# Meta rows stacked in one product, sample retention on column groups, four banks late in the first projection

### What is the reference?

```python
xn = rmsnorm(h, norm1_g)
z = einsum('btd,de->bte', xn, w_in)        # split into rq, rk, rv, rg, fq, fk, fv, ff, ga, gb
rq, rk = rotary(rq, pos), rotary(rk, pos) * RET_QK_DIM ** -0.5     # 4 heads of 128
# retention of a chunk, per head
scores = einsum('bhnd,bhmd->bhnm', q, k) * decay
y = einsum('bhnm,bhmv->bhnv', scores, v) + einsum('bhnd,bhdv->bhnv', q * exp(lg * (n + 1)), state)
new_state = exp(lg * c_len) * state + einsum('bhmd,bhmv->bhdv', k * exp(lg * (c_len - 1 - n)), v)
ret_o = silu(rg) * groupnorm(y) * gn_g
fox_o = softmax(fq @ fk.T * scale + cq - ck, causal) @ fv          # 8 heads of 128
m = sigmoid(ga) * (ret_o @ w_ret_out) + sigmoid(gb) * (fox_o @ w_fox_out)
h = h + m @ w_o
y = h + relu(rmsnorm(h) @ w_ff1) ** 2 @ w_ff2
```

### Which lines change?

Four things are done. In `kx`, only the 16 meta rows of the few block are used (the samples' weights there are zero), and the three products of their high and low parts are stacked on partitions 0, 32 and 64 of one product of 80 rows, the padding between them zeroed. The samples' part of the retention of each head leaves `ret_out` and is done for all four heads after the last one, each head writing a group of 32 rows of one bank, with padded operands; statistics, norm and transposes of the sample rows then run on 128 rows once. The last five blocks of the first projection use four banks in turn instead of two. In the first four chunks of the first projection, the high by high products of the four blocks are issued ahead of the products that need a low part.

```diff
 SC_BANKS = OUT - SC
+ROW_PARTS = (0, 32, 64)
...
-    rqg = place(100.8125, "rqT_decayed", [P, RH, MINE])
-    scT = place(102.875, "ret_scores_T", [P, 2, P + OWN_S])
+    rqg = place(100.8125, "rqT_decayed", [P, RH, P])
+    scT = place(102.875, "ret_scores_T", [P, 2, P])
+    scTs = place(117.0625, "ret_scores_T_sample", [FEW, RH, QUAD])
+    rqgs = place(117.5625, "rqT_decayed_sample", [P, RH, QUAD])
     kw_own = place(104, "k_end_rows", [P, RH * P])
...
@@ -480,13 +486,21 @@
         b = i % (NB - 1)
         return rtx[0:m, 2, b:b + 1] if b < OTHERS else x_root(B_FEW, m)
 
+    def again_rows(b):
+
+        return P if b < B_FEW else NM
+
+    def stacked(x):
+
+        return slice(ROW_PARTS[x], ROW_PARTS[x] + NM)
+
     def few_parts(n, c0, c1):
 
         return dense(n)[0:FEW, c0:c1], dense(n)[FEW_LO:FEW_LO + FEW, c0:c1]
 
     def dense(n):
 
-        return ps[:, (SC + n if n < FIRST else DENSE + n % 2), :]
+        return ps[:, (SC + n if n < FIRST else DENSE + n % (FIRST if n < N_RK + NB else 2)), :]
 
     def turn(g):
         return ps[:, TURN + g % 2, :]
...
@@ -639,6 +653,7 @@
 
             gaps = xf[:].rearrange("p k (x c) -> p k x c", x=2)[:, :, :, FEW:]
             nc.gpsimd.memset(gaps.bitcast(F32), 0.0).then_inc(pool_ok, 1)
+            nc.gpsimd.memset(kxr_hi[:, B_FEW, :].bitcast(F32), 0.0).then_inc(kxz_ok, 1)
 
             pool.wait_ge(xT_in[0], 16)
             for b in range(NB):
...
@@ -738,8 +756,10 @@
                 return nc.tensor.matmul(out, a_hi, b_hi, start=False, stop=last)
 
             def dense_free(n):
-                if n >= FIRST + 2:
+                if n >= N_RK + NB:
                     wait_dense_read(pe, n - 2)
+                elif n >= 2 * FIRST:
+                    wait_dense_read(pe, n - FIRST)
 
             def turn_free(g):
                 if g >= 2:
...
@@ -772,11 +792,20 @@
                 nc.tensor.matmul(ps[:, DENSE, 0:P], ones[:], ones[:], start=True, stop=True)
 
             for k in range(KC):
+                wh, wl = part(w_hi, U_RK + k // 4, 4)[:, k % 4, :], part(w_lo, U_RK + k // 4, 4)[:, k % 4, :]
+                if k < FIRST:
+                    pe.wait_ge(w_hi_ok, k + 1)
+                    pe.wait_ge(x1_hi_ok, k + 1)
+                    for b in range(FIRST):
+                        nc.tensor.matmul(dense(N_RK + b), x_cols(1, k, b), wh, start=k == 0, stop=False)
+                pe.wait_ge(w_lo_ok, k + 1)
                 pe.wait_ge(x1_lo_ok, k + 1)
-                pe.wait_ge(w_lo_ok, k + 1)
-                wh, wl = part(w_hi, U_RK + k // 4, 4), part(w_lo, U_RK + k // 4, 4)
                 for b in range(FIRST):
-                    mm = three(dense(N_RK + b), x_cols(1, k, b), x_cols(0, k, b), wh[:, k % 4, :], wl[:, k % 4, :], k == 0, k == KC - 1)
+                    if k < FIRST:
+                        nc.tensor.matmul(dense(N_RK + b), x_cols(1, k, b), wl, start=False, stop=False)
+                        nc.tensor.matmul(dense(N_RK + b), x_cols(0, k, b), wh, start=False, stop=False)
+                        continue
+                    mm = three(dense(N_RK + b), x_cols(1, k, b), x_cols(0, k, b), wh, wl, False, k == KC - 1)
                     if k == KC - 1:
                         mm.then_inc(dense_done, 1)
 
...
@@ -792,18 +821,22 @@
             def kx(half):
                 for b in range(NB - 1):
                     i = half * (NB - 1) + b
-                    m = block_rows(b)
                     pe.wait_ge(kxr_lo_ok, b + 1)
                     pe.wait_ge(xs_lo_ok, i + 1)
                     for c in range(4):
                         if half and b == 0:
                             pe.wait_ge(kx_t, c + 1)
-                        xh, xl = xs_hi[0:m, i % AGAIN, c * P:c * P + P], xs_lo[i % AGAIN][0:m, c * P:c * P + P]
-                        mm = three(ps[:, SC + c, :], xh, xl, kxr_hi[0:m, b, :], kxr_lo[0:m, b, :], b == 0, b == NB - 2)
+                        if b == B_FEW:
+                            mm = nc.tensor.matmul(ps[:, SC + c, :], xs_hi[0:STACK, i % AGAIN, c * P:c * P + P], kxr_hi[0:STACK, b, :],
+                                                  start=False, stop=True)
+                            continue
+                        xh, xl = xs_hi[:, i % AGAIN, c * P:c * P + P], xs_lo[i % AGAIN][:, c * P:c * P + P]
+                        mm = three(ps[:, SC + c, :], xh, xl, kxr_hi[:, b, :], kxr_lo[:, b, :], b == 0, False)
                     mm.then_inc(kx_used, 1)
                     if i == 0:
                         pe.wait_ge(r_ok, 1)
                         pe.wait_ge(const_in, CONSTS)
+                        wait_dense_read(pe, N_RK + FIRST + TURN)
                         nc.tensor.matmul(turn(G_ROOT)[:, 0:OWN_S], root_few[:], ident[0:FEW, FIRST_MINE:FEW], start=True, stop=True)
                         nc.tensor.matmul(turn(G_ROOT)[:, OWN_S:MINE], root_own[:], ident[:], start=True, stop=True).then_inc(turn_done, 1)
 
...
@@ -850,14 +883,22 @@
                 wait_turn_read(pe, g_rsc(h))
                 y = ps[:, SC + h, :]
                 nc.tensor.matmul(y[:, 0:RV], scT[:, h % 2, 0:P], rv[1][:, hv], start=True, stop=False)
-                nc.tensor.matmul(y[:, 0:RV], rqg[:, h, OWN_S:], S[:, h, :], start=False, stop=True)
-                nc.tensor.matmul(y[0:OWN_S, RV:], scT[0:FEW, h % 2, P:], rv[0][0:FEW, hv], start=True, stop=False)
-                nc.tensor.matmul(y[0:OWN_S, RV:], rqg[:, h, 0:OWN_S], st0[:, h, :], start=False, stop=True).then_inc(y_done, 1)
+                nc.tensor.matmul(y[:, 0:RV], rqg[:, h, :], S[:, h, :], start=False, stop=True).then_inc(y_done, 1)
                 g = g_st(h)
                 turn_free(g)
                 nc.tensor.matmul(turn(g)[:, 0:RV], kw_own[:, h * P:h * P + P], rv[1][:, hv], start=True, stop=True)
                 nc.tensor.matmul(turn(g)[:, RV:], kw_few[0:FEW, h * P:h * P + P], rv[0][0:FEW, hv],
                                  start=True, stop=True).then_inc(turn_done, 1)
+
+            def ret_out_samples():
+
+                wait_turn_read(pe, g_rsc(RH - 1))
+                y = ps[:, SC, RV:]
+                for h in range(RH):
+                    nc.tensor.matmul(y[QUAD * h:QUAD * h + QUAD, :], scTs[:, h, :], rv[0][0:FEW, h * RV:h * RV + RV], start=True, stop=False)
+                for h in range(RH):
+                    mm = nc.tensor.matmul(y[QUAD * h:QUAD * h + QUAD, :], rqgs[:, h, :], st0[:, h, :], start=False, stop=True)
+                mm.then_inc(y_done, 1)
 
 
             def turn_fox(i):
@@ -883,6 +924,8 @@
                     ret_scores(i)
                 if 1 <= i <= RH:
                     ret_out(i - 1)
+                if i == RH:
+                    ret_out_samples()
                 x = i - YN_AFTER
                 if 0 <= x < YN_GROUPS:
 
...
@@ -894,9 +937,8 @@
                             c = (4 * x + e) * P
                             mm = nc.tensor.transpose(turn(g)[:, e * P:e * P + P], yn[:, c:c + P], ident[:])
                     else:
-                        for k in range(KC):
-                            mm = nc.tensor.transpose(turn(g)[:, k * OWN_S:k * OWN_S + OWN_S], yns[0:OWN_S, k * P:k * P + P],
-                                                     ident[0:OWN_S, 0:OWN_S])
+                        for e in range(2):
+                            mm = nc.tensor.transpose(turn(g)[:, e * P:e * P + P], yns[:, e * P:e * P + P], ident[:])
                     mm.then_inc(turn_done, 1)
 
             LF_GROUPS = ((0, 1, 2, 3), (4, 5, 6, B_FEW), (B_OWN,))
...
@@ -1126,21 +1168,26 @@
 
             def key_weights(b):
 
-                m = block_rows(b)
+                m = again_rows(b)
                 rows = kxr[0:m, b, :] if b < B_FEW else rows_k[0][0:m, :]
                 act.wait_ge(rot_ok, b + 1)
+                if b == B_FEW:
+                    act.wait_ge(kxz_ok, 1)
                 for h in range(RH):
                     c = slice(h * P, h * P + P)
                     ins = nc.scalar.activation(kxr_hi[0:m, b, c], rows[:, c], ACT.Copy, scale=kprior[0:m, b, h:h + 1])
+                    if b == B_FEW:
+                        ins = nc.scalar.activation(kxr_hi[stacked(1), b, c], rows[:, c], ACT.Copy, scale=kprior[0:m, b, h:h + 1])
                 ins.then_inc(kxr_hi_ok, 1)
 
 
             act.dma_start(g1T[:], norm1_gT).then_inc(first_in, 16)
             act.wait_ge(pool_ok, 1)
             nc.scalar.activation(warm[:], ones[:, 0:1], ACT.Sqrt)
-            act.wait_ge(first_in, 16)
             for k in range(KC):
                 split_hi(act, U_RK + k // 4, k % 4)
+                if k == 0:
+                    act.wait_ge(first_in, 16)
                 act.wait_ge(x1_in[k], 16)
                 nc.scalar.activation(x1_hi[:, k, :], x1_raw[:, k, :], ACT.Copy, scale=g1T[:, k:k + 1]).then_inc(x1_hi_ok, 1)
             for c in range(len(X_CHUNKS)):
@@ -1162,9 +1209,12 @@
                     nc.scalar.copy(kx_hi[half][:, c, :], kxt[:, c % 2, :]).then_inc(kx_hi_ok, 1)
 
```

(57 more changed lines are left out.)

### What did one profiled run look like?

One profiled execution on the slowest core, in us unless ns is written; L12 is line 12 of the kernel. 1 busy time (PEld: TensorE's weight loads), 2 busy tenths in 40 slices (PEclk: granted clock), 3 DMA queues, 4 the chain that ended last, 5 costly groups with the idle time before them and its releaser, 6 DMA issues.

```text
span 654.6 us, 10308 instructions; the slowest of 8 cores (648.7 to 654.6 us)
## 1 busy us (share of the span) xinstructions
PE 634.2 (97%) x4234; PEld 574.2 (88%) x4234; DVE 273.9 (42%) x692; ACT 189.2 (29%) x514; POOL 56.3 (9%) x103
## 2 busy tenths in 40 slices
PE   8989999999999999999999997998999999999997
PEld 6868787887768888899999996998889999999997
DVE  4698884643656353432134036555221324331000
ACT  5693533432323343302211253244220011110000
POOL 0112101000011221200000202113100000000000
PEclk9999999999999999999999998799999999999999
DMA  8976534544002510503044398989996999999300
GB/s 216 301 235 178 134 100 116 160 134 131 26 34 96 147 53 34 163 2 87 1 117 144 86 246 285 273 256 260 327 338 224 334 341 346 344 349 318 152 18 18
DMA packets 26191, 116.57 MB, mean 178 GB/s; under 512 B 4824, under 2 KB 6392, under 8 KB 17056
## 3 DMA queue, kind: packets, MB, share of 16 engines
q1 hardware_dynamic: 17136, 86.04, 41.5%
q0 software_dynamic: 8864, 29.86, 15.9%
q10 hardware_dynamic: 144, 0.00, 0.0%
HBM read 108.41 MB, written 7.48 MB: 177 GB/s over the span
## 4 chain that ended last, share of the span: by engine, by line
PE 79%; DMA 10%; ACT 4%; SPq 2%; DVE 2%; issue 1%; POOL 0%; DVEq 0%; ACTq 0%; POOLq 0%
PE banks L939 19%; PE banks L736 13%; PE banks L738 13%; PE banks L737 13%; PE banks L1088 9%; DMA cache_v_rows<-cache_fox_v 4%; DMA fkT_head<-fox_keys_T 3%; PE banks L976 2%; PE banks L762 2%; PE banks L763 2%; DMA x_rest_T<-x_rest 2%; ACT x_squares L1125 1%; PE banks L870 1%; ACT k_weighted_rows_hi L1134 1%; DMA x_rows_again<-x_tok 1%
## 5 line engine op out<-in xcount | busy, mean ns | idle before, releaser
L736 PE MATMUL banks<-w_hi,x_first_lo 128*128 128x512 f32 (+1 forms) x192 | 69.9, 364 | 2.0 <-DVE x_first_lo L1495 2.0
L737 PE MATMUL banks<-w_lo,x_first_hi 128*128 128x512 f32 (+1 forms) x192 | 68.6, 357 | 0.0
L738 PE MATMUL banks<-w_hi,x_first_hi 128*128 128x512 f32 (+1 forms) x192 | 68.6, 357 | 0.0
L736 PE MATMUL banks<-w_hi,x_rest_lo 128*128 128x512 f32 (+1 forms) x144 | 52.0, 361 | 2.3 <-issue 2.3
L737 PE MATMUL banks<-w_lo,x_rest_hi 128*128 128x512 f32 (+1 forms) x144 | 51.5, 358 | 0.0
L738 PE MATMUL banks<-w_hi,x_rest_hi 128*128 128x512 f32 (+1 forms) x144 | 51.5, 357 | 0.0
L549 DVE TENSOR_TENSOR w_lo<-w_raw,w_hi 128x2048 fp32r<-128x2048 f32 (+2 forms) x24 | 37.2, 1579 | 27.7 <-ACT w_hi L544 27.7
L736 PEld LDWEIGHTS banks<-w_hi,x_first_lo 128*128 128x128 f32 x192 | 36.1, 188 | 7.4 <-DVE x_first_lo L1495 2.7
L738 PEld LDWEIGHTS banks<-w_hi,x_first_hi 128*128 128x128 f32 x192 | 36.1, 188 | 4.3
L737 PEld LDWEIGHTS banks<-w_lo,x_first_hi 128*128 128x128 f32 x192 | 36.1, 188 | 3.9
L1225 ACT ACTIVATE row_squares<-banks 128x128 f32<-128x128 f32 x64 | 16.8, 277 | 66.8 <-PE banks L738 66.8
(11 more groups left out here) (332 smaller groups left out, 1259.1 us busy)
## 6 DMA issues: line engine op xcount, KB each, us to landing
w_raw<-w_own SPq DMA_DIRECT2D x21, 1024.0 KB, 18.4
w_plain<-w_own SPq DMA_DIRECT2D x21, 1024.0 KB, 17.2
w_extra<-w_own SPq DMA_DIRECT2D x18, 1024.0 KB, 16.9
w_raw<-w_strips SPq DMA_DIRECT2D x10, 1024.0 KB, 8.2
fkT_head<-fox_keys_T POOLq DMA_DIRECT2D x8, 536.0 KB, 9.6
neg_cumsum_bc<-neg_cumsum POOLq DMA_DIRECT2D x8, 536.0 KB, 11.6
w_raw<-w_fv SPq DMA_DIRECT2D x6, 688.0 KB, 6.8
x_rows<-x_tok POOLq DMA_DIRECT2D x8, 512.0 KB, 7.1
```

Source lines behind the costliest of these rows:

```text
L736: nc.tensor.matmul(out, a_lo, b_hi, start=first, stop=False)
L737: nc.tensor.matmul(out, a_hi, b_lo, start=False, stop=False)
L738: return nc.tensor.matmul(out, a_hi, b_hi, start=False, stop=last)
```

### How fast was the old version?

| what | value |
|---|---|
| runs of the kernel before | 653.35, 675.94 and 696.97 us |
| profiled execution's own time | 656.37 us |
| its span (slowest core, core 0) | 654.6 us |
| spans of the 8 cores | 648.7 to 654.6 us |
| TensorE matmul busy | 634.2 us, 97% |
| VectorE busy | 273.9 us, 42% |
| ScalarE busy | 189.2 us, 29% |
| idle of TensorE ahead of L736 on first blocks, until VectorE's `x_first_lo` | 2.0 us |
| L762 and L763, few rows of the projections (stretch 50.6 to 54.2 us) | 16 matmuls, no idle |
| L898, the 8 small transposes of the normed sample rows, from 228.48 us | 0.58 us |
| granted TensorE clock, mean of core 0 | 0.992 |

### What was predicted before the run?

TensorE was taken to bound the kernel, busy 634.2 of 654.6 us. Terms 3.7 + 3.2 + 0.3 = 7.2 us gave 649 from the profiled 656.4 or 646 from the lowest 653.35; 648 us was taken, range 640 to 658.

### Did it help?

Change in run time: -1.1%.

Set against the kernel before, the changed kernel takes 0.9892 of its time, with a 95% interval of 0.9861 to 0.9922: on the profiled 656.37 us that is 7.1 us less. Its times were 651.20, 670.07, 648.27 and 648.37 us, median 649.79; those of the kernel before were 653.35, 675.94, 696.97 and 657.72 us, median 666.83. The two medians stand further apart than the ratio says, because some executions on either side ran with a lower granted clock on one die, and the ratio leaves those out.

The account below looks back on a forecast made before the run.

Parts of the forecast that it names:

- the early idle: First projection: 2.3 us ahead of a late block and up to 2.0 us at the start should go; neither counted as gain.
- what holds the place: Fourth row block's low part: loads, VectorE and ScalarE work not shortened; TensorE's wait there 0.6 us, then up to 5.
- the stacked meta rows: Few block of kx: 8 of 24 matmuls stay, 16 fewer with starts 0.23 us apart, giving 3.7 us.
- the samples: Sample retention of four heads: row groups side by side take 1.0 us instead of 4.2, giving 3.2 us.
- The transposes: Sample rows: two full transposes in place of eight small ones, giving another 0.3 us.
- The feared way: Stacked rows' copies delay VectorE's step by some microseconds, samples' row groups don't overlap, reordered retention waits: ends at 660 us.

### Why the prediction came out as it did

**The main cause.** The kernel gained 7.1 us (a ratio of 0.9892, 0.9861 to 0.9922) because TensorE, which is busy 97% of the time, has fewer matmuls to issue in the weighted keys and in the samples' retention. With those two parts alone, and the four banks and the high-first order put back, the kernel still took 0.9913 of the time (0.9883 to 0.9944). That is 5.7 of the 7.1 us. With the four banks and the high-first order alone it took 1.0007 (0.9974 to 1.0041). Whether these two give something beside the others stays open: 0.9892 and 0.9913 lie within each other's intervals.

**Right: the early idle is not gained.** The forecast counted nothing for the idle time of 2.0 us at the start and of 2.3 us ahead of a late block, since TensorE would arrive earlier at the reloaded rows and wait there, "up to 5 us". It waits 4.8 us there on core 0, where it had waited 0.6, and 4.11 us on the mean of eight cores, where it had waited 0.14. The products that these rows feed begin 1.85 us earlier and the second projection behind them only 1.07 us earlier, although 2.1 us of matmul work were taken out of that half: the wait ahead of the fourth block takes 1.6 us back, and matmuls at the lower granted clock some 1.3 us. The forecast had no term for this clock.

**Right in kind, wrong in what holds the place.** The forecast put the wait down to loads and to VectorE and ScalarE work that the change doesn't shorten. There are two waits with two holders. The one ahead of the first block hangs in part on ScalarE's squares and the reload behind them: with the squares taken over 64 of 1024 columns it fell from 2.38 to 1.49 us. On three of the eight cores ScalarE waits for that reload; on the other five, and with the short squares on all, it waits for VectorE's steps of the root mean squares. The one ahead of the fourth block hangs on order, and here the change does lengthen the work: ScalarE's eight small products for the stacked rows stand ahead of it instead of four. With the reloaded rows split ahead of the few rows' rotation and key weights this wait vanished on all cores, and the kernel took 0.9861 (0.9841 to 0.9882), 2.0 us less than the whole change.

**Wrong in size: the stacked meta rows.** The step was 16 matmuls at 0.23 us, 3.7 us. In the second half, where nothing else interferes, 2.11 us were saved and not 1.87. The 48-row products of the kernel before began 0.32 us after the 128-row product ahead of them instead of 0.23, their second came after 0.34, and the product behind them again after 0.32:

```profile
112.28 0.40 PE L738 MATMUL banks<-k_weighted_rows_hi,x_rows_again_hi 128*128 128x512 f32 x1
112.60 0.50 PE L736 MATMUL banks<-k_weighted_rows_hi,x_rows_again_lo 48*128 48x512 f32 x1
112.94 0.39 PE L737 MATMUL banks<-k_weighted_rows_lo,x_rows_again_hi 48*128 48x512 f32 x1
...
115.23 0.39 PE L738 MATMUL banks<-k_weighted_rows_hi,x_rows_again_hi 48*128 48x512 f32 x1
115.55 0.50 PE L762 MATMUL banks<-w_lo,x_few_hi_then_lo 128*128 128x512 f32 x1
```

In the changed kernel the 80-row product begins 0.23 us after a 128-row one (113.33 to 113.56), and the product behind the four comes on time. The Trainium skill, TensorEngine Tiling (Array Packing), Key Properties, says that a change of tiling mode drains TensorE; the trace fits this as far as 0.1 to 0.2 us at each border between 128 and 48 rows goes, but no run shows that the mode changes there.

In the first half about 0.9 us went back: the stacked rows need four more copies on ScalarE, which stand ahead of the fourth reloaded block, and with the stacked rows but without the four banks and the high-first order the wait there is 1.0 us on every core, where it had been 0.14 on the mean. This is the first of two steps that failed: the prediction named these copies only as the way to a slower kernel, and put them at nothing in the sum. Net, the stacked rows give 2 x 2.11 - 0.9 = 3.3 us, if the first half saves as much as the second.

**Wrong in size: the samples.** The step was 4.2 us down to 1.0, a gain of 3.2. The matmuls came out near that: 1.14 us for all four heads, 3.7 times less. The Trainium skill, TensorEngine Tiling (Array Packing), Theoretical Speedup, allows up to four times where the small dimension is at most 32; the trace agrees with 3.7. But the samples' two products per head (four instructions) had stood between the transposes of the keys and the next product into their bank, and hid ScalarE's copy out of it. Before, ScalarE's copy ended at 161.79 us, ahead of that product; now TensorE is there first:

```profile
161.22 0.57 ACT L1209 COPY fkT_stage<-banks 128x512 f32<-128x512 f32 x1
162.51 0.70 PE L858 MATMUL banks<-rv_own,k_end_rows 128*128 128x256 f32 x2
```

```profile
160.06 0.57 ACT L1259 COPY fkT_stage<-banks 128x512 f32<-128x512 f32 x1
160.68 0.70 PE L889 MATMUL banks<-rv_own,k_end_rows 128*128 128x256 f32 x2 [0.31 <-ACT fkT_stage L1259]
```

Three waits of 0.3 us appear there, 0.9 us in all, and the stretch from the first retention score to the first transpose of normed rows shrank by 2.11 us only. This is the second step that failed: the sum put this cost at nothing. With the samples' part alone put into the kernel before, the same three waits and the same shorter stretch show (59.95 us, where it was 62.08). The transposes gave 0.46 us instead of 0.3.

**The sum.** 3.3 + 2.1 + 0.5 = 5.9 us stand against the forecast 7.2. The kernel with these parts and without the four banks and the high-first order gained 5.7 us, which fits. Over the eight cores of the whole change 7.1 us are measured in the mean spans. Stage by stage, 5.75 of them are the earlier start of the second projection (1.07), the second half of the weighted keys (2.11), the retention (2.11) and the transposes (0.46). Some 0.6 us lie between the second projection and the retention, where two cores of the kernel before had a granted clock of 0.97 from 83 to 146 us and none has it after. The last 0.7 us lie behind the transposes, where TensorE's waits fell from 8.5 to 7.3 us on the mean, most of it waits for loads; whether the change causes that stays open. The near match of 7.2 and 7.1 is thus partly luck: two terms were sized too high, each by a side effect that was left out, and gains that the forecast had no term for made up for it. The forecast of 648 us lies 1.8 us below the median of 649.79; it was set against the profiled execution of 656.4 us and the lowest of 653.35.

**The feared way.** The sum on the other side, 660 us, wanted the samples' four groups of 32 rows not to overlap. They do (1.14 us for all four heads). The delay by the copies was real, but 0.9 us.

### What carries over to other kernels?

Idle time of the bottleneck is gained only if nothing behind it is pinned by another chain: before idle is closed, look for the next wait of the same engine and ask what sets its end. When instructions are taken out of a full engine, look at what they were hiding; a short copy behind them may surface as a wait. New small operations on an engine that isn't busy still cost where they stand in its order, and here moving the reloaded rows ahead of them brought 2.0 us (with intervals that overlap), and the two parts that closed idle time brought nothing by themselves.

### What did the runs show of the hardware?

The granted clock's loss moved with the idle time. On core 1 of the kernel before, the idle of 2.77 us that ends at 43.8 us is followed by the lower level, 1.2 GHz (a granted clock of 0.50), for some 3 us. Windows (us; busy time of PE, PEld, DVE, ACT, POOL; then granted clock, DMA share, GB/s):

```profile
43.80:46.00 2.20, 2.18 (x5) 1.81 (x6) 2.07 (x5) 2.20 (x7) 0.57 (x1) 0.50 0.60 164
46.00:48.00 2.00, 2.00 (x8) 1.57 (x7) 2.00 (x8) 2.00 (x7) 0.00 (x0) 0.79 0.68 238
48.00:50.00 2.00, 2.00 (x10) 1.61 (x10) 0.87 (x4) 2.00 (x7) 0.00 (x0) 1.00 0.01 2
```

On core 0 of the kernel after, the same happens behind the wait of 2.87 us that ends at 58.4 us, and once more from 71.9 us, behind the wait of 1.89 us:

```profile
58.40:62.00 3.60, 3.60 (x9) 2.89 (x10) 2.11 (x5) 0.72 (x1) 0.00 (x0) 0.53 0.94 284
62.00:66.00 4.00, 4.00 (x20) 3.08 (x19) 3.86 (x9) 0.00 (x0) 0.54 (x1) 1.00 1.05 372
...
71.20:73.00 1.80, 1.80 (x6) 1.49 (x7) 1.77 (x6) 1.79 (x5) 0.00 (x0) 0.72 0.30 114
73.00:75.00 2.00, 2.00 (x6) 1.54 (x6) 1.97 (x6) 1.98 (x2) 0.00 (x0) 0.50 0.00 0
...
77.00:83.00 6.00, 6.00 (x27) 4.83 (x26) 3.63 (x2) 0.30 (x1) 1.07 (x2) 1.00 0.38 96
```

At the lower level the matmuls start 0.43 us apart instead of 0.23, six to eight of them each time, which costs 1.3 to 1.6 us. From 31 to 57 us five of eight cores were at 0.93 before and none after; from 57 to 83 us none was below 1.00 before, and six were at 0.87 to 0.93 after. The four banks and the high-first order alone do this: with them alone no core was below 1.00 in the first stretch and five were in the second, and with the whole change but these two all eight were at 0.87 to 0.93 in the first and at 1.00 in the second. Not every wait has such a loss behind it, and not every loss a wait ahead of it: cores 6 and 7 of the kernel after waited 1.5 to 2.2 us twice and stayed at 1.00, core 0 of the kernel before waited 2.29 us and did too, and cores 6 and 7 of the kernel before fell at about 113.5 and 114.5 us with no idle ahead, right behind the twelve products of 48 rows. No core of the kernel after fell there. With ScalarE's squares cut to 64 columns in the whole change all eight cores stayed at 1.00 in both stretches, and this was most of why the second projection then began 1.85 us earlier: the first of the products began 0.50 us earlier, and the other 1.35 us are nearly all lost clock that came back, since the wait at the fourth block stayed as it was (1.74 and 1.69 us). So here the wait that was closed and opened again elsewhere brought its clock loss along.
